# Splitting the exponential of an attention map into one operation for each accumulator bank

**Trace summary.** How to read it: one execution, slowest core, us unless ns; L and a number is a source line. 1 busy time by engine, 2 the same in 40 slices (tenths; PEclk the granted TensorE clock), 3 DMA queues, 4 the chain that set the end, 5 groups by cost and what they waited for, 6 DMA issues and landing times.

```text
span 1429.3 us, 27105 instructions
## 1 busy us (share of the span) xinstructions
PE 1366.3 (96%) x10357; PEld 1320.5 (92%) x10357; DVE 864.7 (60%) x1764; ACT 570.4 (40%) x1252; POOL 77.5 (5%) x102
## 2 busy tenths in 40 slices
PE   5899999999999999999999999999999999999998
PEld 2799889999989999999999988999998999999998
DVE  2566676556555598777565467754755567654355
ACT  2566555334453222213343555542445422222242
POOL 0100000010000000100010000001100000001000
PEclk9999999999999999999999999999999999999999
DMA  9412212123012342465232211112221134213322
GB/s 320 151 59 64 75 38 67 33 72 111 30 30 93 126 137 70 130 175 176 71 119 79 88 43 57 55 60 74 75 67 31 34 120 143 75 50 106 121 72 75
DMA packets 106308, 127.71 MB, mean 89 GB/s; under 512 B 4076, under 2 KB 92744, under 8 KB 106184
## 3 DMA queue, kind: packets, MB, share of 16 engines
q1 hardware_dynamic: 101560, 110.76, 24.2%
q0 software_dynamic: 4624, 15.22, 3.6%
HBM read 119.66 MB, written 6.31 MB: 88 GB/s over the span
## 4 chain that ended last, share of the span: by engine, by line
PE 78%; DVE 11%; issue 5%; ACT 4%; POOL 1%; DMA 0%; DVEq 0%; SPq 0%; ACTq 0%; POOLq 0%
PE G L1437 37%; PE G L1435 19%; PE BK L1451 8%; PE TO L1532 3%; PE TP L1519 3%; PE TP L1493 2%; PE S L1510 1%; DVE w_lo L1086 1%; DVE neg_max L1258 1%; POOL rs L753 1%; PE BK L1462 1%; PE S L1513 1%; PE S L1512 1%; DVE h_lo L1362 1%; ACT w_hi L876 1%
## 5 line engine op out<-in xcount | busy, mean ns | idle before, releaser
L1086 DVE TENSOR_TENSOR w_lo<-w_raw,w_hi 128x512 fp32r<-128x512 f32 x312 | 208.2, 688 | 116.5 <-ACT w_hi L876 115.3
L1437 PE MATMUL G<-h_lo,w_hi 128*128 128x320 f32 x1472 | 248.9, 311 | 0.0
L1437 PE MATMUL G<-h_hi,w_lo 128*128 128x320 f32 x1472 | 248.7, 311 | 0.0
L1437 PE MATMUL G<-h_hi,w_hi 128*128 128x320 f32 x1472 | 248.1, 311 | 0.0
L1437 PEld LDWEIGHTS G<-h_lo,w_hi 128*128 128x128 f32 x1472 | 223.0, 188 | 0.5
L1437 PEld LDWEIGHTS G<-h_hi,w_lo 128*128 128x128 f32 x1472 | 223.1, 188 | 0.2
L1437 PEld LDWEIGHTS G<-h_hi,w_hi 128*128 128x128 f32 x1472 | 222.0, 188 | 0.8 <-issue 0.3
L876 ACT ACTIVATE w_hi<-w_raw 128x512 fp32r<-128x512 f32 x312 | 184.9, 623 | 18.9 <-DMA w_raw<-in_w_branch 13.7
L963 ACT ACTIVATE tg<-G 128x320 f32<-128x320 f32 x128 | 55.7, 435 | 237.4 <-PE G L1437 236.0
L1435 PE MATMUL G<-w_hi,h_hi 128*128 128x256 f32 x960 | 138.3, 287 | 5.0 <-DVE ra L1371 3.2
L999 ACT ACTIVATE work<-S,neg_max 128x640 f32<-128x640 f32 (+1 forms) x120 | 85.1, 710 | 144.2 <-DVE neg_max L1258 129.8
(11 more groups left out here) (226 smaller groups left out, 1589.9 us busy)
## 6 DMA issues: line engine op xcount, KB each, us to landing
w_raw<-in_w_mgate SPq DMA_DIRECT2D x32, 1024.0 KB, 5.4
w_raw<-in_w_in SPq DMA_DIRECT2D x30, 1024.0 KB, 5.5
w_raw<-in_w_ada SPq DMA_DIRECT2D x17, 1024.0 KB, 5.3
w_raw<-in_w_branch SPq DMA_DIRECT2D x32, 256.0 KB, 5.8
w_raw<-in_w_out SPq DMA_DIRECT2D x8, 1024.0 KB, 4.9
early_raw<-in_w_ada SPq DMA_DIRECT2D x6, 1024.0 KB, 11.8
work<-in_x_sample POOLq DMA_DIRECT2D x4, 512.0 KB, 6.0
work<-gate_rows POOLq DMA_DIRECT2D x4, 512.0 KB, 5.0
```

The lines of the kernel that those rows point to most:

```text
L1086: V.tensor_tensor(w_lo[:, s.n % 2, a:b, :], raw_rows(s), w_hi[:, s.n % 2, a:b, :].bitcast(F32), ALU.subtract).then_inc(lo_done, 1)
L1437: ins = mm(g[:, 0:HALF], a[:, w, kt, c], b[:, kt, half], start=first, stop=last)
```

**Starting point.**

| what | value |
|---|---|
| median of 3 runs | 1430.44 us (1427.73 to 1431.5) |
| the profiled execution | 1431.54 us |
| its span | 1429.3 us |
| granted PE clock, mean | 0.996 of full |
| PE busy | 1366.3 us (96%) |
| DVE busy | 864.7 us (60%) |
| ACT busy | 570.4 us (40%) |

**Computes.**

```python
def gqa_attention(q, k, v):                  # branch B, 4 heads
    s = einsum("bqhgd,bshd->bhgqs", qb, k) * scale
    p = softmax(s, axis=-1)
    return einsum("bhgqs,bshd->bqhgd", p, v)

def diff_attention(q, k, v, lam):            # branch D, 4 heads, 2 components each
    s = einsum("bqhcd,bshcd->bhcqs", qb, k) * scale
    p = softmax(s, axis=-1)
    a = p[:, :, 0] - lam * p[:, :, 1]
    return einsum("bhqs,bshe->bqhe", a, v)
```

**Change tried.** The exponential of a latent map becomes two operations of 128x320, one for each bank, each with a sum of its own in `e_half`; `comb` adds the two sums first. The semaphore counts two for each exponential. The products of a latent map that follows a latent map wait for the first half before those of the first bank, and for the second half before those of the second bank.

```diff
+                s.split_before = last_map[0]
+                last_map[0] = s.t > 0
...
+        e_half = sb("e_half", [P, 8, 2])
...
                         if s.t == 0:
-                            src, dst = S[:, 512 * i:512 * i + P], e_slot(s.es + i)[:, 0:P]
-                        else:
-                            src = S[:, :].rearrange("p (a n) -> p a n", a=2)[:, :, 0:HALF]
-                            dst = e_slot(s.es + i).rearrange("p (a n) -> p a n", a=2)
-                        nc.scalar.activation(dst, src, ACT.Exp, bias=neg_max[:, col:col + 1],
-                                             accum_out=e_sum[:, col:col + 1]).then_inc(exp_done, 1)
+                            nc.scalar.activation(e_slot(s.es + i)[:, 0:P], S[:, 512 * i:512 * i + P], ACT.Exp, bias=neg_max[:, col:col + 1],
+                                                 accum_out=e_sum[:, col:col + 1]).then_inc(exp_done, 2)
+                            continue
+                        for a in range(2):
+                            nc.scalar.activation(e_slot(s.es + i)[:, HALF * a:HALF * (a + 1)], S[:, 512 * a:512 * a + HALF], ACT.Exp,
+                                                 bias=neg_max[:, col:col + 1], accum_out=e_half[:, col, a:a + 1]).then_inc(exp_done, 1)
...
-                    dve.wait_ge(exp_done, s.exps)
+                    dve.wait_ge(exp_done, 2 * s.exps)
+                    if s.t > 0:
+                        m = 2 if s.br == "D" else 1
+                        after(V.tensor_reduce(e_sum[:, col:col + m], e_half[:, col:col + m, :], AX.X, ALU.add))
...
                 elif k == "map":
                     if s.sc_exp:
-                        pe.wait_ge(exp_done, s.sc_exp)
+                        pe.wait_ge(exp_done, 2 * s.sc_exp - (s.split_before and s.t > 0))
...
-                        for out, keys in outs:
+                        for j, (out, keys) in enumerate(outs):
+                            if j and s.sc_exp and s.split_before:
+                                pe.wait_ge(exp_done, 2 * s.sc_exp)
```

More of the change, by code:

```diff
@@ L342, in number @@
     raws, comb_of, v_tiles = {}, {}, {}
+    last_map = [False]
     for s in plan:
```

**Outcome.** Slower: a run takes 0.56% more time than it did.

The changed kernel took 1438.3 us (median of 4 runs, 1437.14 to 1438.89) against 1430.24 us before (median of 4 runs): a ratio of 1.0056, 95% interval 1.0044 to 1.0068. It is 8 us slower. The profiled execution has a span of 1436.8 us against 1429.3 us.

A forecast was written before the change was run, and what follows sets the result against it. The prediction took the matmul engine, busy 96% of the span, to bound the kernel. Against 0.4 us saved in D's waits it allowed 1 to 2 us for added scalar and vector work: 1431.5 us, range 1426.5 to 1437.5.

The forecast's parts named there:

- The matmul engine (PE) bounds the kernel, and only its stops matter.: Whole kernel: PE is busy 96% of the span; it idles 8.3 us over 12 waits for the exponential at map products.
- The added work on the scalar and vector engines falls mostly into their idle time: 1 to 2 us.: Scalar engine gets 26 us more, vector engine 14 us; mostly idle time, but in-order queues cost 1 to 2 us.
- In D the earlier first product is given back: Branch D's map products: first starts 0.36 us earlier, second leaves its wait at 1.256 us instead of about 1.29 us.
- The gain given back leaves the waits 0.4 us shorter in all.: Branch D's waits ahead of map products: some 0.03 us saved at each of 12, 0.4 us in all.
- 64 added sums of about 0.22 us fall into idle time too.: Vector engine: 64 small sums of about 0.22 us, 14 us in all, judged by the small ratio operation, mostly in idle time.
- Branch B has no wait to shorten and so nothing to gain.: Branch B's map products, two per bank: some 0.35 us would be gained, but line 1512 has no wait.
- The other side, 4.3 us faster because the first product hides the work behind it,: Branch D's waits shrink by 0.36 us each, 4.3 us in all, giving 1426 us; no chance of its own given.

**Why the prediction was wrong.**

The prediction was 1431.5 us, range 1426.5 to 1437.5 us, with no real change as the likeliest; the kernel took 1438.3 us against 1430.2 us. **The main cause: the split holds the scalar engine (ACT) 0.24 us longer at each latent map, at a place in its queue where evictions (copies out of the accumulators) and weight splits (`w_hi`) wait behind it; the vector engine (DVE) works on what these give it (`w_lo` from `w_hi`) ahead of the next map's maximum, so that comes later too. Two small copies on ACT behind the unsplit exponential, 0.21 us together, with nothing else changed, cost 5.4 of the 8 us (1435.31 us against 1429.92 us); the same copies ahead of the exponential cost nothing clear of noise (1430.53 us, ratio 1.0004, 0.9995 to 1.0014).**

- *The matmul engine (PE) bounds the kernel, and only its stops matter.* Right. Set against each other matmul by matmul, the two traces differ by 3.71 and 3.69 us in the two stages of branch D's maps (the D stages) and by at most 0.51 us in a stage of B's.
- *The added work on the scalar and vector engines falls mostly into their idle time: 1 to 2 us.* This is the step that failed. The prediction named the path, an engine worked in order with weight splits and further exponentials behind, but priced it by the idle time on average. ACT idled 129.8 us ahead of the 96 exponentials of latent maps, while it waited for the maximum; the added time comes behind the exponential, where that idle time does not take it up. In place of 1 to 2 us, the copies alone cost 5.4 us there. From the end of a map's products to the start of its maximum the mean over the 96 latent maps went from 0.72 us to 0.83 us with the split, 0.84 us with the copies behind the exponential and 0.72 us with the copies ahead of it (from the records of the traces). The section "Per-instruction lifecycle: what the profiler-reported window actually captures" of the Trainium skill's page Perfetto Trace Analysis says that "ACT/DVE/GPSIMD are strict FIFO"; the two placements of the copies agree with that.
- *In D the earlier first product is given back, because the second product comes out of its wait when it did before.* Right in mechanism. In one map the second product came about 1.18 us after the start of the exponential in both kernels. On average the two halves and their reads took 1.13 us against 0.89 us for the one, 0.24 us more, where 0.267 us was estimated. That the estimate came so near is in part luck: a half took 0.524 us, not the 0.435 us taken from a tanh of the same shape, but an operation's start overlaps the end of the one before by 0.1 us, which was left out. On the page ScalarE: Activation LUTs of the Trainium skill, "What ACT_TABLE_LOAD costs", a bias read from a tile adds about 93 ns to an operation, and operations back to back overlap by about 93 ns; the 524 against 437 ns here (exponential with a bias tile, tanh without) and the 0.1 us agree, though no run tries the bias by itself.
- *The gain given back leaves the waits 0.4 us shorter in all.* Wrong, a term left out. A product that waits alone costs the one behind it too: in 22 places where PE now stops between a map's two products, the matmul behind the second one started 0.25 us after it instead of 0.145 us. That is 22 x 0.105 = 2.3 us. It is read from the traces; no run isolates it. By the same start times the 7.4 us of the D stages are 4.3 us up to the second product (0.65 us gained ahead of the first, 4.95 us lost ahead of the second), 2.4 us at the matmul behind it and 0.7 us elsewhere; the copies behind the exponential lose 4.6 us up to the second product, nothing at the matmul behind it and 0.8 us elsewhere, 5.4 us in all. So this term is of the size of what the copies left unexplained.
- *64 added sums of about 0.22 us fall into idle time too.* Nearly right. They took 0.15 us each. With one exponential and the sum the kernel took 1430.91 us (ratio 1.001); with the split and without the sum 1437.03 us (ratio 1.005).
- *Branch B has no wait to shorten and so nothing to gain.* Right that it gained nothing; its two map stages lost 0.44 and 0.51 us.
- *The other side, 4.3 us faster because the first product hides the work behind it,* did not come about. Waiting bank by bank gained 1.3 us in the D stages against waiting for both halves (1439.62 us), which is less than what the longer pair cost.

**What to carry to other kernels.**

Before an operation is split to release a buffer earlier, ask what stands behind it in its engine's queue: here the 0.24 us more that two pieces took delayed all of that, although the engine was idle 60% of the time. Idle time ahead of an operation, where the engine waits for its input, did not absorb work added behind it (5.4 us); the same work put ahead of the wait cost nothing clear of noise. And follow the delay through the next in-order queue to the next map's input before calling it slack.

**Of the hardware, not expected.**

- A split wait in front of two short matmuls mostly hides itself in this profile: the listed wait ahead of the latent maps' products fell from 7.6 to 7.1 us while PE's busy time at these products rose from 34.6 to 40.3 us. Where PE stopped, the second product started up to 0.51 us after the first instead of 0.25 us, and the records show only 0.1 us of that as idle. The starts of the matmuls show the whole stop.
- A matmul whose predecessor had just come out of a wait alone started 0.25 us after it, where one behind two products that ran together started 0.145 us after the second.
- Two operations of 320 columns with their sums took 1.13 us to the end of the second read, one of 640 took 0.89 us (means of 96 maps).
